# Dense layers with one plain fp32 product per weight block in place of three rounded ones

## The chip, the cores and the metric

The program runs on one core of one Trainium2 chip. The metric is the device time of one execution in microseconds (us). The kernel before took 1557.22, 1566.85 and 1562.05 us in three runs, median 1562.05. Runs of this kernel thus differ by about 5 us to either side, 0.3%.

## The reference, cut to what matters

Two layers of a small language model are computed for 256 prompt tokens and 8 x 4 sample tokens, 288 tokens in all (`T`), with model width 1024 (`D`). All inputs, weights and outputs are fp32.

```python
# even layer
(qa, ka, va), (qb, kb, vb) = split_even(rms_norm(h, norm_mix_even), w_in_even)   # 1024 -> 3072
h = h + merge_even(attention_a, attention_b, w_out_even)                          # 1024 -> 1024
h = h + swiglu(rms_norm(h, norm_ffn_even), w1_ffn, w3_ffn, w2_ffn)                # 1024 -> 2816 (twice) -> 1024
# odd layer
proj = einsum('btd,de->bte', rms_norm(h, norm_mix_odd), w_in_odd)                 # 1024 -> 4624
h = h + concat(hgrn_out, ssm_out) @ w_out_odd                                     # 1536 -> 1024
h = h + moe_swiglu(rms_norm(h, norm_ffn_odd), w_router, we1, we3, we2)            # 8 experts of 3584, top 2
```

The change concerns the dense products: `w_in_even`, `w_out_even`, `w1_ffn`, `w3_ffn`, `w2_ffn`, `w_in_odd` and `w_out_odd`. The expert products, the attention and the two recurrences are not touched.

## The kernel before, in words

Activations stand transposed: a chunk is 128 channels on the partitions by 288 tokens. A dense layer is a set of 128 x 128 weight tiles; each tile is the stationary operand of TensorE, a chunk of 288 tokens is the moving one, and the sum over chunks is kept in one PSUM bank for each 128 output channels. There are 24x8 such tiles in the query/key/value product, 8x8 in the even output product, 44x8 in the two upward FFN products, 22x8 in the downward one, 36x8 in the odd input product (its last 16 columns apart) and 12x8 in the odd output product: 1168 tiles.

Each tile is multiplied in three rounded passes. ScalarE copies half a weight block (128 x 2048 values) to the type fp32r, `w_hi` (`Split.round_hi`, L484), VectorE subtracts that from the block and gets the rest, `w_lo` (`Split.take_lo`, L490); the activations are split into `x_hi` and `x_lo` in the same way (`LateNorm`, `SplitInput`, `Hidden.round` and `Hidden.take`). TensorE then adds up w_hi x_hi, w_hi x_lo and w_lo x_hi (`Split.products`, L500, L501, L507; in other places L833 to L838, L1070, L1075, L1601 to L1604, L1702 to L1707, L1830 to L1835). The last 16 columns of `w_in_odd` are already multiplied as plain fp32, 8 matmuls on L1857, and so are the matmuls on L2637 (sums of squares in the SSM stage), L328 (sums for the norms), L234 (fillers) and the experts' on L3177 and L3193.

The weights come as blocks of 2 MB through a ring of three slots in SBUF. SyncE issues the loads (`Kernel.stream`, L270 to L281): a load waits for `freed` of the block that had the slot before. In the kernel before, `freed` is the VectorE instruction that made the last `w_lo` of the block, so that a slot is empty while TensorE still multiplies from the rounded copies.

The program is a row of stages (`k.stage()`): `stage_load_qkv`, `stage_attention`, `stage_out_even`, `stage_ffn_up`, `gemm_rows` (down), `stage_in_odd`, `stage_hgrn`, `stage_ssd`, `gemm_rows` (odd output), `stage_experts`. Between two stages all engines meet: none begins the next before each, SyncE too, has issued all of its own. Within a stage every engine follows its own written list, and waits on semaphores. In `stage_attention` some tiles of the even output product are put between the attention's own matmuls. The second attention's keys are loaded by SyncE into ring slot 2 at the end of `stage_load_qkv` (L912).

## Time and profile before

| what | value |
|---|---|
| median of three runs | 1562.05 us |
| span of the profiled execution, first to last instruction | 1559.3 us |
| instructions | 37417 |
| TensorE busy | 1529.4 us, 98% of the span |
| VectorE, ScalarE busy | 34%, 24% |
| expert products (L3177, L3193) busy | 567.5 and 299.4 us |

The profile gives the span of the profiled execution and no time of its own beside it; the median of the runs is 2.75 us above that span. An instruction of TensorE is recorded as a weight load (PEld) and a matmul (PE). A matmul's recorded duration holds the time until its last result is out, so matmuls that follow each other overlap in the record: what one costs is read from the distance of the starts, not from the duration. A plain fp32 matmul leaves two records of each kind, a rounded one leaves one.

### The profile page before, as it was taken

The numbers are of one execution on the slowest core, as the hardware profiler recorded it, in microseconds if no ns is written. First come the engines' busy times: TensorE is split into PE (matmuls) and PEld (weight loads), VectorE is DVE, ScalarE is ACT, GpSimd is POOL, SyncE is SP. The second block draws the span as 40 slices with busy tenths as digits, with TensorE's granted clock in tenths as the row PEclk, the third lists the DMA queues.
The fourth block names the chain that finished last, engine by engine and source line by source line (L and its number), as shares of the span: only waits on it lengthen the run. The fifth ranks groups of instructions, "written<-read, shape, count | busy, mean of one in ns | idle before, by whom it ended". The sixth has DMA issues, their size and how long they took to land.

```text
span 1559.3 us, 37417 instructions
## 1 busy us (share of the span) xinstructions
PE 1529.4 (98%) x16837; PEld 1138.0 (73%) x16837; DVE 530.6 (34%) x787; ACT 368.4 (24%) x560; POOL 44.9 (3%) x51
## 2 busy tenths in 40 slices
PE   9989999999999999999999999999999999999997
PEld 8976799999999967933766745736767546666665
DVE  6468656553569778441101011011011011010113
ACT  4248444442437486200000000000000000000001
POOL 0000000000000000000000000000000000000000
PEclk9999999999999999899999999999999999999999
DMA  9566635544354463599999999999999999999995
GB/s 352 205 228 212 201 124 172 183 162 144 130 172 176 157 162 104 196 418 420 355 395 415 413 406 416 400 418 415 404 415 417 405 414 417 400 415 412 410 415 222
DMA packets 144488, 479.44 MB, mean 307 GB/s; under 512 B 32184, under 2 KB 61632, under 8 KB 129747
## 3 DMA queue, kind: packets, MB, share of 16 engines
q1 hardware_dynamic: 141404, 469.07, 78.2%
q0 software_dynamic: 2064, 5.66, 0.9%
q8 instruction: 132, 2.16, 0.6%
q10 hardware_dynamic: 871, 2.42, 0.4%
q14 instruction: 17, 0.14, 0.0%
HBM read 463.55 MB, written 13.55 MB: 306 GB/s over the span
## 4 chain that ended last, share of the span: by engine, by line
PE 57%; DVE 0%; ACT 0%; issue 0%; DVEq 0%
PE ps L3177 37%; PE ps L3193 19%; PE ps L3153 0%; PE ps L3239 0%; PE ps L3221 0%; PE ps L3202 0%; PE ps L3227 0%; PE ps L3209 0%; DVE act L3397 0%; DVE act L3387 0%; DVE tail_rows L3387 0%; DVEq L3044 0%; ACT xn_tokens L3452 0%; DVE at_first L3274 0%; PE ps L3160 0%
## 5 line engine op out<-in xcount | busy, mean ns | idle before, releaser
L3177 PE MATMUL ps<-up_ring,item_x 128*32 128x448 f32 x6000 | 567.5, 539 | 0.0
L3177 PEld LDWEIGHTS ps<-up_ring,item_x 128*32 128x32 f32 x6000 | 305.2, 110 | 255.8 <-issue 157.6
L3193 PE MATMUL ps<-down_ring,hid_t 128*32 128x256 f32 x5376 | 299.4, 379 | 1.1
L3193 PEld LDWEIGHTS ps<-down_ring,hid_t 128*32 128x32 f32 x5376 | 231.0, 110 | 69.3 <-issue 10.0
L3359 DVE TENSOR_TENSOR hid<-hid,ps 128x1344 f32<-128x1344 f32 x16 | 24.9, 1554 | 661.9 <-PE ps L3177 660.5
L490 DVE TENSOR_TENSOR w_lo_dense<-ring,w_hi_dense 128x2048 fp32r<-128x2048 f32 x53 | 121.3, 2290 | 99.7 <-ACT w_hi_dense L484 99.6
L484 ACT CAST w_hi_dense<-ring 128x2048 fp32r<-128x2048 f32 x53 | 100.8, 1902 | 89.5 <-PE ps L507 82.0
L3437 ACT COPY item_y<-ps 128x512 f32<-128x512 f32 x8 | 4.7, 586 | 429.2 <-PE ps L3193 429.2
L1702 PE MATMUL ps<-x_hi_dense,w_hi_dense 128*128 128x288 f32 x352 | 94.8, 299 | 1.8 <-PEq L1589 1.8
L1703 PE MATMUL ps<-x_lo_dense,w_hi_dense 128*128 128x288 f32 x352 | 94.6, 295 | 0.0
L3433 ACT ACTIVATE hid<-ps 128x1344 f32<-128x1344 f32 x16 | 20.6, 1290 | 270.4 <-PE ps L3177 248.2
L500 PE MATMUL ps<-x_hi_dense,w_hi_dense 128*128 128x288 f32 x272 | 73.8, 299 | 0.0
L501 PE MATMUL ps<-x_lo_dense,w_hi_dense 128*128 128x288 f32 x272 | 73.6, 295 | 0.0
L1702 PEld LDWEIGHTS ps<-x_hi_dense,w_hi_dense 128*128 128x128 f32 x352 | 66.2, 188 | 2.0 <-issue 2.0
L1703 PEld LDWEIGHTS ps<-x_lo_dense,w_hi_dense 128*128 128x128 f32 x352 | 66.1, 188 | 0.1
L500 PEld LDWEIGHTS ps<-x_hi_dense,w_hi_dense 128*128 128x128 f32 x272 | 51.2, 188 | 0.5 <-issue 0.5
L501 PEld LDWEIGHTS ps<-x_lo_dense,w_hi_dense 128*128 128x128 f32 x272 | 51.1, 188 | 0.0
L1707 PE MATMUL ps<-x_hi_dense,w_lo_dense 128*128 128x288 f32 x352 | 50.4, 296 | 0.0
L500 PE MATMUL ps<-x_hi_hidden,w_hi_dense 128*128 128x288 f32 x176 | 49.0, 292 | 0.7 <-PEq L1682 0.7
L501 PE MATMUL ps<-x_lo_hidden,w_hi_dense 128*128 128x288 f32 x176 | 48.9, 295 | 0.0
L1707 PEld LDWEIGHTS ps<-x_hi_dense,w_lo_dense 128*128 128x128 f32 x352 | 48.0, 188 | 0.0
L500 PE MATMUL ps<-x_hi_qkv,w_hi_qkv 128*128 128x288 f32 x176 | 47.8, 297 | 0.0
(525 smaller groups left out, 1704.4 us busy)
## 6 DMA issues: line engine op xcount, KB each, us to landing
up_ring<-in_we_dram SPq DMA_DIRECT2D x250, 896.0 KB, 7.4
down_ring<-in_we_dram SPq DMA_DIRECT2D x112, 1024.0 KB, 10.8
ring<-in_w_ffn_dram SPq DMA_DIRECT2D x23, 1024.0 KB, 7.8
ring<-in_w_in_odd_dram SPq DMA_DIRECT2D x9, 2048.0 KB, 7.8
ring<-in_w_in_even_dram SPq DMA_DIRECT2D x5, 2048.0 KB, 15.8
ring<-in_w_ffn_dram SPq DMA_DIRECT2D x5, 2048.0 KB, 7.7
ring<-in_w_out_odd_dram SPq DMA_DIRECT2D x3, 2048.0 KB, 8.9
odd_layer<-in_we_dram SPq DMA_DIRECT2D x6, 896.0 KB, 14.3
```

Source lines behind the costliest of these rows:

```text
L484: act.copy(self.view(self.hi, h), raw).then_inc(*self.hi_done.up())
L490: dve.tensor_tensor(self.view(self.lo, h), self.halves[h][2], self.view(self.hi, h).bitcast(F32), ALU.subtract)\
L500: pe.matmul(out, hi[:, c, cols], x[0][:, r, :], start=first and c == 0, stop=False)
L501: pe.matmul(out, hi[:, c, cols], x[1][:, r, :], start=False, stop=False)
L1702: pe.matmul(hidden.bank(m, w), hi[:, c, w, :], x[0][:, c, :], start=c == 0, stop=False)
L1703: pe.matmul(hidden.bank(m, w), hi[:, c, w, :], x[1][:, c, :], start=False, stop=False)
L1707: mm = pe.matmul(hidden.bank(m, w), lo[:, c, w, :], x[0][:, c, :], start=False, stop=c == DC - 1)
L3177: mm = pe.matmul(k.ps[32 * q:32 * q + 32, 3 * w + g, 0:FW], xg[:, c, g, :], block_of[:, q, :], start=c == 0, stop=c == DC - 1, skip_group_ ...
L3193: mm = pe.matmul(k.ps[32 * q:32 * q + 32, 6 + g // 2, 256 * (g % 2):256 * (g % 2) + 256], hidT[:, 2 * r + j, g, :], block_of[:, j, 256 * q ...
L3359: dve.tensor_tensor(hid[:, :, :], hid[:, :, :], k.ps[:, 3:6, 0:FW], ALU.mult).then_inc(mult_done, 1)
L3433: act.activation(hid[:, :, :], k.ps[:, 0:3, 0:FW], ACT.Silu).then_inc(silu_done, 1)
L3437: act.copy(y[:, 0:2, :], k.ps[:, 6, :].rearrange("p (g d) -> p g d", g=2)).then_inc(y_copied, 1)
```

## The change

Every dense tile is one plain fp32 matmul, straight from the block in the ring and from one fp32 copy of the activations. The fp32r copies, their buffers and all instructions that made them are gone, and so are the waits on them. ScalarE still multiplies the activations by the norm's gain (`weigh_chunk`), once, to fp32.

The ring keeps three slots of 2 MB. A block is `freed` by the last matmul that reads it (`done` or `row_done`), since TensorE now reads the slot itself. `SLOT_OF` names the slot of each block; the last block of the odd output product has a buffer of its own. `w1_ffn` and `w3_ffn` come as blocks of 512 columns in turn, not as pairs of 256, so `stage_ffn_up` computes four tiles of the gate, then four of the other factor; `Hidden` takes, gates and multiplies them in fours. `gemm_rows` computes four chunks for all eight banks, then the next four, six at the end of the downward product. In the first stage SyncE issues block 3, with its wait, ahead of the tables for the later stages, and block 7 after the keys. In `stage_attention` 24 plain matmuls of the even output product (L840 of the changed kernel) stand where 36 rounded ones stood.

TensorE's list in the middle of `stage_ffn_up`, before: the end of one pair of tiles and the start of the next. Names of `x` are activations, of `w` the rounded weights.

```order
L1703 MATMUL ps<-x_lo_dense,w_hi1_dense 128x288
L1707 MATMUL ps<-x_hi_dense,w_lo1_dense 128x288 [waits lo_done]
L1707 MATMUL ps<-x_hi_dense,w_lo1_dense 128x288 x15
L1702 MATMUL ps<-x_hi_dense,w_hi0_dense 128x288 [waits scaled,hi_done]
L1703 MATMUL ps<-x_lo_dense,w_hi0_dense 128x288
```

The same place in the changed kernel, where one row of `x7` and the one ahead of it are the 8 matmuls of one output tile.

```order
L1404 MATMUL ps<-x_dense,ring 128x288 [waits taken,block_loaded1]
L1404 MATMUL ps<-x_dense,ring 128x288 x7
L1404 MATMUL ps<-x_dense,ring 128x288 [waits taken]
L1404 MATMUL ps<-x_dense,ring 128x288 x7
L1404 MATMUL ps<-x_dense,ring 128x288 [waits hidden_made,block_loaded2]
L1404 MATMUL ps<-x_dense,ring 128x288 x7
```

Three matmuls for each tile (48 for a pair of output tiles) have become one (16 for the pair), and the waits on rounding have become waits on the load of the block and on VectorE having emptied the bank.

SyncE's list at the end of `stage_load_qkv` and the start of the attention, before. `lo_done` counts VectorE's rests, L912 loads the keys.

```order
L279 DMA ring<-in_w_in_even_dram 128x8x512 [waits lo_done] x3
L279 DMA ring<-in_w_out_even_dram 128x8x512 [waits lo_done] x2
L912 DMA ring<-in_cache_win_k_dram 128x2x512 [waits lo_done]
L912 DMA ring<-in_cache_win_k_dram 128x2x512 x3
L779 UNCONDITIONAL_BRANCH
L977 UNCONDITIONAL_BRANCH [waits barrier_Pool_Activation_PE_DVE_SP_release]
```

And in the changed kernel, where `product_done` counts TensorE's finished tiles and L686 loads the keys.

```order
L279 DMA ring<-in_w_in_even_dram 128x8x512 [waits product_done] x2
L279 DMA ring<-in_w_out_even_dram 128x8x512 [waits product_done]
L686 DMA ring<-in_cache_win_k_dram 128x2x512 [waits product_done]
L686 DMA ring<-in_cache_win_k_dram 128x2x512 x3
L279 DMA ring<-in_w_out_even_dram 128x8x512 [waits product_done]
L581 UNCONDITIONAL_BRANCH
L747 UNCONDITIONAL_BRANCH [waits barrier_Pool_Activation_PE_DVE_SP_release]
```

The load of the keys now waits for the stage's last matmul, and five loads are issued between that and the meeting of the engines.

The diff, cut to its core:

```diff
-EARLY_SLOTS = 3
+RING = 3
+UP_PAIRS = -(-FF // WCOLS)
+OUT_EVEN, UP_FIRST = 6, 8
+DOWN_FIRST = UP_FIRST + 2 * UP_PAIRS
+IN_ODD_FIRST = DOWN_FIRST + -(-FC // 4)
+OUT_ODD_FIRST = IN_ODD_FIRST + 10
+
+
+SLOT_OF = [0, 1, 2, 0, 1, 2, 0, 1] + [(2, 0, 1)[n % 3] for n in range(OUT_ODD_FIRST + 2 - UP_FIRST)] + [5]
...
-        for n in range(FF // 256):
-            blocks.append((n, "pair", 256))
+        for n in range(UP_PAIRS):
+            blocks += [cols(i[name], WCOLS * n, min(WCOLS, FF - WCOLS * n)) for name in ("w1_ffn", "w3_ffn")]
...
+        for n in range(self.issued, upto):
+            at = SLOT_OF[n]
+            if at in SLOT_OF[:n]:
+                sp.wait_ge(*self.freed[max(m for m in range(n) if SLOT_OF[m] == at)])
+            loaded = self.count(f"block_loaded{at}")
+            sp.dma_start(self.slot(n), self.blocks[n][0]).then_inc(*loaded.up(16))
             self.landed[n] = loaded.sem, loaded.total
             self.issued = n + 1
...
-    def round_chunk(self, act, c, x):
-        act.mul(self.parts[0][:, c, :], x, self.gain(c)).then_inc(*self.rounded.up())
-
-    def take_chunk(self, dve, c, x):
-        dve.wait_ge(*self.rounded.at(self.lead + c + 1))
-        dve.scalar_tensor_tensor(self.parts[1][:, c, :], x, self.gain(c), self.parts[0][:, c, :].bitcast(F32),
-                                 ALU.mult, ALU.subtract).then_inc(*self.rest.up())
+    def weigh_chunk(self, act, c, x):
+        act.mul(self.x[:, c, :], x, self.k.vec[:, self.first + c:self.first + c + 1]).then_inc(*self.weighted.up())
 
     def await_chunk(self, pe, c):
         if self.lead + c >= 0:
-            pe.wait_ge(*self.rest.at(self.lead + c + 1))
+            pe.wait_ge(*self.weighted.at(self.lead + c + 1))
...
-class Split:
...
-    def round_hi(self, act, h):
-        if h >= len(self.halves):
-            return
-        n, first, raw, _ = self.halves[h]
-        if first:
-            act.wait_ge(*self.k.arrived(n))
-        if h >= (4 if self.own else 2):
-            act.wait_ge(*self.used(h - 2))
-        act.copy(self.view(self.hi, h), raw).then_inc(*self.hi_done.up())
-
-    def take_lo(self, dve, h):
-        if h >= len(self.halves):
-            return
-        self.await_hi(dve, h)
-        dve.tensor_tensor(self.view(self.lo, h), self.halves[h][2], self.view(self.hi, h).bitcast(F32), ALU.subtract)\
-           .then_inc(*self.lo_done.up())
-
-    def products(self, pe, out, h, cols, rows, x, first, last, source=None, lo_at=None):
-
-
-        hi, lo = self.view(self.hi, h), self.view(self.lo, h)
-        for c, r in enumerate(rows):
-            if source:
-                source.await_chunk(pe, r)
-            pe.matmul(out, hi[:, c, cols], x[0][:, r, :], start=first and c == 0, stop=False)
-            pe.matmul(out, hi[:, c, cols], x[1][:, r, :], start=False, stop=False)
-        if lo_at:
-            pe.wait_ge(*lo_at)
-        else:
-            self.await_lo(pe, h)
-        for c, r in enumerate(rows):
-            mm = pe.matmul(out, lo[:, c, cols], x[0][:, r, :], start=False, stop=last and c == len(rows) - 1)
-        return mm
...
+def gemm_rows(k, first, x, groups, hidden=None, late=None, norm=None, head=None, dta=None):
+
+
+
+    row_done, added = k.count("row_done"), k.count("residual_added")
+    order, last = ((2, 3, 6, 7, 0, 1, 4, 5) if hidden else range(DC)), groups[-1].stop - 1
+    in_time = DC - 2
+    with k.stage() as block:
+        for g, chunks in enumerate(groups):
+            for n in range(chunks.start // 4, -(-chunks.stop // 4)):
+                k.freed[first + n] = row_done.at(g + (DC if chunks is groups[-1] else 1))
+
+        @block.sync
+        def _(sp):
+            if head:
+                k.stream(sp, len(k.blocks))
+                dta["store_ssm"](sp)
+                head.load(sp)
+                sp.wait_ge(*dta["statep_stored"])
+            else:
+                k.stream(sp, IN_ODD_FIRST + 3)
+
+        @block.tensor
+        def _(pe):
+            for g, chunks in enumerate(groups):
+                for n in range(chunks.start // 4, -(-chunks.stop // 4)):
+                    pe.wait_ge(*k.arrived(first + n))
+                for m in (range(DC) if g else order):
+                    if hidden and g == 0 and m in (4, 5):
+                        pe.wait_ge(*hidden.made.at(m - 3))
+                    if norm and g == 0 and m in dta["sum_banks"]:
+                        pe.wait_ge(*norm.root.at(2))
+                    for c in chunks:
+                        if norm and m == 0 and c >= 4:
+                            pe.wait_ge(*norm.scaled.at(c - 3))
+                        mm = pe.matmul(k.ps[:, m, 0:T], k.slot(first + c // 4)[:, c % 4, P * m:P * m + P], x[:, c, :], start=c == 0, stop=c == last)
+                    if chunks is groups[-1] or m == (DC - 1 if g else order[-1]):
+                        mm.then_inc(*row_done.up())
+                    if head and chunks is groups[-1]:
+                        head.follow(pe, m)
...
-                k.stream(sp, 3)
+                k.stream(sp, 4)
                 sp.dma_start(k.core[:, START:], ins["core_tables"][:, START:]).then_inc(*k.count("tables_in").up(16))
                 sp.dma_start(k.attn[:, :], ins["attn_tables"]).then_inc(*k.count("tables_in").up(16))
...
-                k.stream(sp, 8)
+                k.stream(sp, 7)
                 sp.wait_ge(*k.freed[5])
                 load_window(k, sp, "cache_win_k", keys, 0, [k.count(f"keys_in{b}") for b in range(4)])
+                k.stream(sp, 8)
...
+                    for m in range(2):
+                        mm = pe.matmul(k.ps[:, m, 0:T], k.slot(0)[:, c, P * m:P * m + P], x[:, c, :], start=c == 0, stop=c == DC - 1)
+                        if c == DC - 1:
+                            mm.then_inc(*done.up())
...
                     if u == 3:
-                        out_hi((0, 1), (2, 3))
-                        pe.wait_ge(*lo_done.at(1))
-                        out_lo((0, 1), range(2))
+                        out_products((0, 1), (2, 3))
...
                     if u == 3:
-                        out_lo((0, 1), (2, 3))
+                        pe.wait_ge(*k.arrived(OUT_EVEN + 1))
+                        for half in range(2):
+                            pe.wait_ge(*keys_copied[half].at(4 * UNITS))
+                        out_products((5, 6), range(2))
...
                 pe.wait_ge(*copied.at(N_STEPS))
-                pe.wait_ge(*hi_done.at(3))
-                out_hi((2, 3), (0,))
-                out_hi((2,), (1,))
+                pe.wait_ge(*copied_late.at(sum(t for _, t, _ in steps)))
+                out_products((2, 3), range(2))
                 collect_s(UNITS - 1)
-                out_hi((3,), (1,))
-                out_hi((2, 3), (2,))
+                out_products((2, 3), (2, 3))
+                out_products((5, 6), (2, 3))
...
-            k.stream(sp, 8 + EARLY_SLOTS)
+            k.stream(sp, UP_FIRST + 3)
 
         @block.tensor
         def _(pe):
-            for m in range(4):
-                to, hi, lo = sp_.tile(k.ps[:, m, 0:T], m // 2, m % 2)
-                for c in range(4 if m < 2 else 3, DC):
-                    pe.matmul(to, hi(c), x.parts[0][:, c, :], start=False, stop=False, skip_group_check=True)
-                    pe.matmul(to, hi(c), x.parts[1][:, c, :], start=False, stop=False, skip_group_check=True)
-                for c in range(4 if m < 2 else 0, DC):
-                    mm = pe.matmul(to, lo(c), x.parts[0][:, c, :], start=False, stop=c == DC - 1, skip_group_check=True)
+            for m in range(DC):
...
+                for c in range(4 if m in begun else 0, DC):
+                    mm = pe.matmul(k.ps[:, m, 0:T], k.slot(OUT_EVEN + m // 4)[:, c, P * (m % 4):P * (m % 4) + P], k.act[:, c, :],
+                                   start=c == 0, stop=c == DC - 1, skip_group_check=True)
...
+    def take(self, dve, b):
+
+        if b >= 2:
+            dve.wait_ge(*self.made.at(4 * (b - 1)))
+        for j in range(self.tiles(b)):
+            dve.wait_ge(*self.done.at(8 * b + j + 1))
+            dve.tensor_tensor(self.one(b)[:, j, :], self.k.ps[:, j, 0:T], self.norm.rstd[:, :], ALU.mult).then_inc(*self.taken.up())
+
+    def gate(self, act, b):
+        for j in range(self.tiles(b)):
+            act.wait_ge(*self.taken.at(4 * b + j + 1))
+            act.activation(self.one(b)[:, j, :], self.one(b)[:, j, :], ACT.Silu).then_inc(*self.gated.up())
+
+    def scale(self, dve, b):
+        n = self.tiles(b)
+        one = self.one(b)[:, 0:n, :]
+        dve.wait_ge(*self.gated.at(4 * b + n))
+        dve.tensor_tensor(one, one, self.norm.rstd[:, :].unsqueeze(1).broadcast_to([P, n, T]), ALU.mult).then_inc(*self.scaled.up())
+
+    def multiply(self, dve, b):
+        for j in range(self.tiles(b)):
+            if b < UP_PAIRS - 1:
+                dve.wait_ge(*self.done.at(8 * b + 4 + j + 1))
+            dve.tensor_tensor(self.x[:, 4 * b + j, :], self.k.ps[:, 4 + j, 0:T], self.one(b)[:, j, :], ALU.mult).then_inc(*self.made.up())
...
+            for b in range(UP_PAIRS):
                 for w in range(2):
-                    for c in range(DC):
-                        if m == w == 0:
-                            norm.await_chunk(pe, c)
-                        pe.matmul(hidden.bank(m, w), hi[:, c, w, :], x[0][:, c, :], start=c == 0, stop=False)
-                        pe.matmul(hidden.bank(m, w), hi[:, c, w, :], x[1][:, c, :], start=False, stop=False)
-                sp_.await_lo(pe, m)
-                for w in range(2):
-                    for c in range(DC):
-                        mm = pe.matmul(hidden.bank(m, w), lo[:, c, w, :], x[0][:, c, :], start=False, stop=c == DC - 1)
-                mm.then_inc(*done.up())
-                if m == 1:
-                    norm.sum(pe, SUM)
+                    block_of = k.slot(UP_FIRST + 2 * b + w)
+                    pe.wait_ge(*k.arrived(UP_FIRST + 2 * b + w))
+                    for j in range(hidden.tiles(b)):
+                        if b:
+                            pe.wait_ge(*(hidden.made if w else hidden.taken).at(4 * (b - 1) + j + 1))
+                        elif 4 * w + j == SUM:
+                            pe.wait_ge(*norm.mean.at(1))
+                        for c in range(DC):
+                            if b == w == j == 0:
+                                norm.await_chunk(pe, c)
+                            mm = pe.matmul(k.ps[:, 4 * w + j, 0:T], block_of[:, c, P * j:P * j + P], x[:, c, :], start=c == 0, stop=c == DC - 1)
+                        mm.then_inc(*done.up())
```

## Rows read from the trace of the kernel before

**Rows 1.** The page: span, busy time of the engines, granted TensorE clock in 40 slices

```profile
span 1559.3 us, 37417 instructions
...
PE 1529.4 (98%) x16837; PEld 1138.0 (73%) x16837; DVE 530.6 (34%) x787; ACT 368.4 (24%) x560; POOL 44.9 (3%) x51
...
PEclk9999999999999999899999999999999999999999
```

**Rows 2.** The page: the chain that ended last, by engine

```profile
PE 57%; DVE 0%; ACT 0%; issue 0%; DVEq 0%
```

**Rows 3.** Stretches: window, its length, busy us (records) by engine, clock, DMA share, GB/s

```profile
213.50:425.50 212.00, 210.02 (x1581) 209.60 (x1580) 117.66 (x141) 90.25 (x91) 0.85 (x2) 1.00 0.47 155
457.50:533.00 75.50, 75.50 (x569) 75.50 (x568) 62.47 (x98) 45.64 (x63) 0.00 (x0) 1.00 0.47 168
...
700.00:1500.00 800.00, 798.90 (x10439) 497.55 (x10435) 71.57 (x59) 34.35 (x36) 40.72 (x42) 1.00 1.00 408
91.50:176.80 85.30, 77.71 (x706) 55.91 (x706) 68.16 (x121) 55.63 (x123) 0.00 (x0) 1.00 0.61 201
```

**Rows 4.** Groups by line and shape, records, busy us, mean ns: rounded FFN matmuls

```profile
L1702 PE MATMUL ps<-x_hi_dense,w_hi_dense 128*128 128x288 f32 x352 | 94.8, 299 | 1.8 <-PEq L1589 1.8
L1703 PE MATMUL ps<-x_lo_dense,w_hi_dense 128*128 128x288 f32 x352 | 94.6, 295 | 0.0
L1707 PE MATMUL ps<-x_hi_dense,w_lo_dense 128*128 128x288 f32 x352 | 50.4, 296 | 0.0
```

**Rows 5.** One line, L1857, then L2637: plain fp32 records, durations in ns

```profile
L1857 PE MATMUL ps<-residual,ring x16: 406/406/417, 453.1 to 456.8; 128*16 128x288 f32 x16
...
L2637 PEld LDWEIGHTS ps<-act,core x16: 186/190/190, 599.2 to 605.2; 128*128 128x128 f32 x16
L2637 PE MATMUL ps<-act,core x16: 406/406/510, 599.2 to 605.5; 128*128 128x288 f32 x16
```

**Rows 6.** TensorE in order of time: start, us until the last end, records

```profile
453.12 4.05 PE L1857 MATMUL ps<-residual,ring 128*16 128x288 f32 x16
...
599.24 1.24 PE L2637 MATMUL ps<-act,core 128*128 128x288 f32 x4 [0.53 <-ACT act L2869]
...
603.68 2.21 PE L2637 MATMUL ps<-act,core 128*128 128x288 f32 x8
```

**Rows 7.** Groups by line: rounding of weights on ScalarE and VectorE

```profile
L484 ACT CAST w_hi_dense<-ring 128x2048 fp32r<-128x2048 f32 x53 | 100.8, 1902 | 89.5 <-PE ps L507 82.0 <-PE ps L1707 4.0 <-PE ps L1835 1.8
...
L490 DVE TENSOR_TENSOR w_lo_dense<-ring,w_hi_dense 128x2048 fp32r<-128x2048 f32 x53 | 121.3, 2290 | 99.7 <-ACT w_hi_dense L484 99.6
```

**Rows 8.** What TensorE waited for: us in total, times, longest

```profile
PE ps L1702 <- PEq L1589: 1.8, 1, 1.8
PE ps L1830 <- PEq L652: 1.3, 1, 1.3
PE ps L500 <- PEq L1682: 0.7, 1, 0.7
```

**Rows 9.** Order of time around the end of the first stage, SyncE's queue and TensorE

```profile
81.98 1.91 SPq L912 DMA_DIRECT2D ring<-in_cache_win_k_dram  x4
...
89.72 0.82 PE L507 MATMUL ps<-x_hi_qkv,w_lo_qkv 128*128 128x288 f32 x5
91.51 0.24 PE L1163 MATMUL ps<-bias,attn 8*128 8x1 f32 x1 [0.97 <-PEq L779]
...
98.53 1.04 PE L1108 MATMUL ps<-core,ring 128*128 128x128 f32 x8
```

**Rows 10.** Loads by SyncE: number, KB each, median us from issue to landing

```profile
ring<-in_w_in_even_dram SPq DMA_DIRECT2D x5, 2048.0 KB, 15.8
ring<-in_w_ffn_dram SPq DMA_DIRECT2D x5, 2048.0 KB, 7.7
...
ring<-in_cache_win_k_dram SPq DMA_DIRECT2D x8, 512.0 KB, 9.2
```

645 lines of the change are left out of this document (147 added, 498 removed).

## The prediction, made before the changed kernel was run

> **What bounds the kernel now.** I read the page first: TensorE is busy for 1529.4 of 1559.3 us, at the full clock in nearly every slice, and VectorE and ScalarE for 34% and 24% [rows 1]. The chain that ended last is TensorE's with next to nothing of the others [rows 2]; its idle time is 29.9 us in the whole span. So what TensorE issues sets the time, and work taken from the other two engines brings nothing unless TensorE waits for it. The stretches by window then show two regimes. From 213.5 to 533 us, the FFN and the odd input product, TensorE is issued without a gap and the DMA engines are busy for 0.47 of the time; in the experts, from 700 to 1500 us, both TensorE and DMA are full [rows 3]. The experts' instructions are the same in both kernels, so that part should keep its length. The dense part is where the time moves.
>
> **Cost of a rounded matmul.** A duration of 295 to 299 ns [rows 4] is latency. The distance of starts is 212.0 us / 1581 = 0.1341 us in the FFN stretch and 75.5 / 569 = 0.1327 in the next [rows 3]; I take 0.134. A weight tile has three: 0.402 us. All 1168 tiles: 3504 x 0.134 = 469.5 us, which go.
>
> **Cost of a plain matmul.** The kernel has plain fp32 matmuls of the same 288 columns. The 8 instructions on L1857 left 16 records, so each is two [rows 5]. The 16 take 4.05 us to the last end, of which the last one's latency is 0.406: (4.05 - 0.406) / 15 = 0.243 us from start to start [rows 6]. L1857 loads only 16 columns of weights. L2637 loads 128, as the changed matmuls do, at 190 ns a load [rows 5]. Its 8 records give (2.21 - 0.406) / 7 = 0.258 and its 4 give (1.24 - 0.406) / 3 = 0.278 [rows 6]. Both fit one gap of 0.347 at the start, where the tile shape changes, and 0.243 for each further record (0.347 + 6 x 0.243 = 1.805; 0.347 + 2 x 0.243 = 0.833). In the changed stages the shape does not change, so I take 0.243 and keep 0.258 as the upper end. A plain tile then costs 0.486 us against 0.402. All tiles: 1168 x 2 x 0.243 = 567.6 us (602.7 at 0.258). **The difference is +98 us** (up to +133).
>
> **Rounding work on ScalarE and VectorE.** The largest groups are 53 casts of 1902 ns and 53 subtractions of 2290 ns, 100.8 and 121.3 us [rows 7]. They go, at a gain of nothing: both engines waited for TensorE in between, and it had no gap [rows 3]. With this cover gone nothing is exposed, since the work itself is gone.
>
> **The ring.** A block of 2 MB now lasts 32 x 0.486 = 15.6 us and its successor in the slot is asked for two blocks, 31 us, ahead of its use. Landing takes 7.7 us, and 15.8 us in the first stage [rows 10]. The later release of the slots costs nothing; DMA at 0.47 has room.
>
> **Ends of stages.** SyncE's loads behind the last matmul hold up the meeting of the engines. At the end of the first stage the four loads of the keys take 1.91 us, 0.48 each, and one of a weight block follows; TensorE ended at 90.54 and began again at 91.51 [rows 9]. Now five issues, 2.4 us, lie in that gap of 0.97: +1.5 us. The keys were issued 8.6 us ahead of TensorE's end and are first read 8.0 us behind it, at 98.53; in the changed kernel they get about 9.5 us, against a median landing of 9.2 [rows 9, 10], so nothing more is due, and at worst, at the 15.8 us of the slowest loads there, 6.3. At the next three boundaries TensorE idled 1.8, 0.7 and 1.3 us [rows 8]. There VectorE's and ScalarE's rounding goes, but one or two issues of 0.48 us behind the last matmul come: -0.5 in sum, between -3.8 (all idle gone) and +2 (four issues on top).
>
> **Attention.** 24 plain tiles, 11.7 us, take the place of 36 rounded matmuls, 4.8 us; this +6.9 is in the sum above. But in the 85.3 us of that stretch TensorE is not busy for 7.6 [rows 3], since the softmax chain on ScalarE and VectorE is in the way, and these lose their casts. So part of the plain tiles falls into time that was idle. Bounds 0 and -7.6; I take -2, nearer to 0, because most of those waits lie ahead of the tiles.
>
> **Sum:** 98 + 1.5 - 0.5 - 2 = +97 us. On the profiled span 1559.3 this is 1656; on the median of the runs, 1562.05, it is **1659 us**.
>
> **A rule that speaks against the change.** What the rows show is that a load of 128 plain columns takes 190 ns and yet a record follows the other in 0.243 us, so loads run beside matmuls [rows 5, 6]. The Trainium skill (TensorE: Matmul & The Clock Gate, Part 3) says that a weight load overlaps a running matmul only where the row groups differ; here every tile uses all rows, and the loads would be exposed. By that the changed kernel would come out as in the first rival below, and the rows speak against it.
>
> **Rivals.**
> (a) Weight loads are not hidden in a long stream, and every record costs what the first of a stretch on L2637 does, 0.347 us. 2336 x 0.347 = 810.6, less 469.5: +341, 1903 us. Against it: 15 of 16 gaps on L1857 and all further ones on L2637. Chance 0.03.
> (b) The distance is 0.258 on average, by small stalls at the waits that now stand ahead of every 8 matmuls: +133 in place of +98, 1694 us. For it: the mean of L2637's longest run [rows 6]. Against: the rounded stream has waits too and shows 0.134 throughout. Chance 0.07.
> (c) Loads come too late, the keys above all, since SyncE's release of slots now hangs on TensorE: +7 or so for the keys' lost lead, 1666 us. It decides when landing takes over 9.5 us. Chance 0.05.
> (d) Faster than before: a plain tile costs one record's time, not two. Then 1168 x 0.243 = 283.8 us replace 469.5: -186, 1376 us. It decides below 0.402 us a tile, 0.201 a record. Against it: 8 instructions of L1857, 16 records, and 3.64 us for 15 gaps [rows 5, 6]. This is also the rival by which the change would not do what it says, trading three passes for one. Chance 0.02. The Trainium skill (Perfetto Trace Analysis, Engine Utilization) gives half the output rate for FP32_LOW_HIGH; read as the rate of a whole product that is this rival, and read as the rate of each of two records it is the forecast, which is how the rows have it.
> Everything idle in TensorE, 29.9 us, would not make up for +98, so no gain on the other engines turns the sign.
>
> **Numbers.** The forecast has a chance of 0.82, with 0.01 for a cost so near break-even that nothing can be measured. Its own range is from 1644 (98 - 7.6 - 3.8, and 5 us for the spread of the runs) to 1675 (the worst keys, +2 at the boundaries, no gain in the attention, 5 us of spread). Towards (b), which ends at 1694, I reach to 1690; (a), (d) and the last part of (b) are left out. Range 1644 to 1690. About 1%, 16 us, is what a measurement of this kernel tells from no change: slower 0.97, same 0.01, faster 0.02.
>
> **What the profile of the changed kernel would show.** The matmuls on L1404, 352 tiles, should have 704 records of 406 ns and starts 0.243 us apart, 171 us in all for the two upward products. TensorE should stay above 97% busy, at the full clock; VectorE and ScalarE should lose at least the 121.3 and 100.8 us of [rows 7]. The gap behind the first stage should grow from 1.0 to about 2.5 us, with SyncE's issues in it. The first experts' matmul should begin some 97 us later, and the experts should take as long as now. Starts 0.26 us apart or more make (b) or (a) true; waits of TensorE for the ring or the keys, (c); one record for each tile, (d). If the experts' part changes by more than 5 us, I have missed something that reaches behind the dense part.

## The result, and the profile after

| | before | after |
|---|---|---|
| median (lowest to highest) of 4 runs each | 1560.36 (1557.22 to 1566.85) us | 1658.97 (1658.63 to 1666.41) us |
| ratio, 95% interval | | 1.0639 (1.0592 to 1.0686) |

The change makes the kernel slower by 6.4%, 98.6 us between these medians. The forecast was 1659 us, in a range of 1644 to 1690. The profiled execution of the changed kernel is its slowest, 1666.41 us with a span of 1664.3; the other three have spans of 1656.5 to 1657.0. What sets it apart is the mean granted clock of TensorE: 0.992, against 0.998 in the other three.

The page of the changed kernel, span, busy times, clock by slice and chain, which answer to [rows 1, 2]:

```profile
span 1664.3 us, 34703 instructions
PE 1633.9 (98%) x15669; PEld 1092.2 (66%) x15669; DVE 345.8 (21%) x636; ACT 217.4 (13%) x446; POOL 45.0 (3%) x51
PEclk9999999999999999997999999999999999999999
PE 54%; DVE 0%; ACT 0%; issue 0%; DVEq 0%
```

TensorE is as full as before, and longer; VectorE lost 184.8 us and ScalarE 151.0, and nothing came of it. The groups of TensorE's instructions that answer to [rows 4] and to the experts' rows, and then what the view of one line says of L1404:

```profile
L1404 PE MATMUL ps<-x_dense,ring 128*128 128x288 f32 x704 | 171.1, 406 | 0.8 <-PEq L1305 0.8
L1404 PEld LDWEIGHTS ps<-x_dense,ring 128*128 128x128 f32 x704 | 133.7, 190 | 38.1 <-issue 1.3
L2822 PE MATMUL ps<-up_ring,item_x 128*32 128x448 f32 x6000 | 567.7, 539 | 0.0
L2838 PE MATMUL ps<-down_ring,hid_t 128*32 128x256 f32 x5376 | 299.6, 379 | 1.1
```

```profile
L1404 PE MATMUL ps<-x_dense,ring x704: 406/406/481, 222.2 to 393.2; 128*128 128x288 f32 x176
```

704 records start between 222.2 and 393.2: 171.0 / 703 = 0.2432 us apart, with weight loads of 190 ns running beside them. The experts' groups have not moved.

Windows by stage show where the time went (columns: start and end of the window, its length; busy time and count of PE, PEld, DVE, ACT, POOL; granted clock; DMA share; GB/s). First the kernel before: attention, even output product, upward products, downward product, odd input product, the odd output product with the router behind it (606.7 to 667.4 us), and the experts.

```profile
91.50:177.10 85.60, 77.71 (x706) 55.94 (x707) 68.16 (x121) 55.66 (x124) 0.00 (x0) 1.00 0.61 201
177.10:199.80 22.70, 20.96 (x156) 20.73 (x157) 13.15 (x18) 9.24 (x11) 0.00 (x0) 1.00 0.88 279
199.80:342.00 142.20, 141.52 (x1059) 141.22 (x1059) 84.93 (x112) 63.82 (x71) 0.00 (x0) 1.00 0.50 163
342.00:413.10 71.10, 69.78 (x529) 69.58 (x529) 30.32 (x28) 26.07 (x21) 0.00 (x0) 1.00 0.46 163
413.10:535.00 121.90, 121.09 (x894) 117.77 (x895) 90.03 (x145) 63.87 (x81) 0.89 (x3) 1.00 0.41 141
606.70:667.40 60.70, 60.30 (x452) 54.66 (x452) 30.80 (x55) 20.31 (x33) 0.00 (x0) 0.89 0.66 221
667.40:1559.30 891.90, 882.03 (x11620) 545.64 (x11616) 106.07 (x128) 42.35 (x53) 40.72 (x42) 1.00 0.99 401
```

The same stages of the changed kernel:

```profile
108.90:201.70 92.80, 85.97 (x719) 61.36 (x719) 61.13 (x113) 49.32 (x114) 0.00 (x0) 0.98 0.73 248
201.70:222.20 20.50, 19.66 (x81) 15.14 (x81) 3.64 (x8) 3.79 (x8) 0.00 (x0) 1.00 0.30 104
222.20:394.50 172.30, 171.46 (x707) 134.07 (x707) 29.57 (x53) 15.46 (x29) 0.00 (x0) 1.00 0.39 134
394.50:481.50 87.00, 85.56 (x352) 66.73 (x353) 4.42 (x10) 3.21 (x6) 0.00 (x0) 1.00 0.31 110
481.50:628.00 146.50, 145.65 (x608) 111.90 (x608) 50.30 (x125) 33.73 (x64) 0.92 (x3) 1.00 0.42 145
699.80:769.30 69.50, 68.31 (x356) 49.98 (x356) 14.13 (x42) 7.49 (x22) 0.00 (x0) 0.92 0.64 224
769.30:1664.30 895.00, 884.75 (x11620) 524.33 (x11616) 106.05 (x128) 42.35 (x53) 40.81 (x42) 0.99 0.98 397
```

In the same order: +7.2, -2.2, +30.1, +15.9, +24.6, +8.8, +3.1. The first stage, before these, took 77.7 us from TensorE's first product to its end and now takes 93.8: +16.1. The five stages of whole dense products (first, upward, downward, odd input, odd output) hold 1104 of the 1168 tiles and grew by 95.5 us in sum, where 1104 x 0.084 = 92.7 was forecast. TensorE's waits in the changed kernel (total, times, longest) answer to [rows 8, 9], and SyncE's queue shows what lies in the first:

```profile
PE ps L930 <- PEq L581: 3.0, 1, 3.0
PE ps L1512 <- PEq L487: 1.5, 1, 1.5
PE ps L515 <- PEq L1381: 0.8, 1, 0.8
PE ps L1404 <- PEq L1305: 0.8, 1, 0.8
```

```profile
105.94 1.91 SPq L686 DMA_DIRECT2D ring<-in_cache_win_k_dram  x4
107.89 0.47 SPq L279 DMA_DIRECT2D ring<-in_w_out_even_dram  x1
```

All five issues, 105.94 to 108.36, stand behind TensorE's last matmul and inside its gap of 3.0 us, which was 0.97.

### The profile page after: what moved, and what is told of

Its sections match the earlier page's. It is cut to its first block, busy times and chain, and to the rows that moved or that the text cites. A ratio compares the mean times of both kernels' runs of the same rounds, so it can differ in the third digit from the quotient of the medians.

```text
span 1664.3 us, 34703 instructions
## 1 busy us (share of the span) xinstructions
PE 1633.9 (98%) x15669; PEld 1092.2 (66%) x15669; DVE 345.8 (21%) x636; ACT 217.4 (13%) x446; POOL 45.0 (3%) x51
## 4 chain that ended last, share of the span: by engine, by line
PE 54%; DVE 0%; ACT 0%; issue 0%; DVEq 0%
PE ps L2822 34%; PE ps L2838 18%; PE ps L2884 1%; PE ps L2798 0%; PE ps L2866 0%; PE ps L240 0%; PE ps L2872 0%; PE ps L2847 0%; PE ps L2854 0%; DVE act L3042 0%; DVE act L3032 0%; DVE tail_rows L3032 0%; DVEq L2689 0%; ACT xn_tokens L3097 0%; PE ps L2805 0%
## 5 line engine op out<-in xcount | busy, mean ns | idle before, releaser
L2822 PEld LDWEIGHTS ps<-up_ring,item_x 128*32 128x32 f32 x6000 | 272.0, 110 | 289.2 <-issue 243.8
L1404 PE MATMUL ps<-x_dense,ring 128*128 128x288 f32 x704 | 171.1, 406 | 0.8 <-PEq L1305 0.8
L1404 PEld LDWEIGHTS ps<-x_dense,ring 128*128 128x128 f32 x704 | 133.7, 190 | 38.1 <-issue 1.3
L1532 PE MATMUL ps<-x_dense,ring 128*128 128x288 f32 (+1 forms) x560 | 136.5, 406 | 0.0
L1532 PEld LDWEIGHTS ps<-x_dense,ring 128*128 128x128 f32 (+1 forms) x560 | 104.7, 187 | 31.3 <-issue 0.9
L515 PE MATMUL ps<-hidden,ring 128*128 128x288 f32 x352 | 85.6, 406 | 0.8 <-PEq L1381 0.8
L649 PE MATMUL ps<-x_qkv,ring 128*128 128x288 f32 x352 | 85.7, 406 | 0.0
L515 PEld LDWEIGHTS ps<-hidden,ring 128*128 128x128 f32 x352 | 66.8, 190 | 19.6 <-issue 1.3
L649 PEld LDWEIGHTS ps<-x_qkv,ring 128*128 128x128 f32 x352 | 66.9, 190 | 18.5
L3006 DVE STREAM_TRANSPOSE hid_t<-hid 128x1344 f32<-128x1344 f32 x16 | 40.9, 2558 | 0.5
```

The lines of the kernel that those rows point to most:

```text
L515: mm = pe.matmul(k.ps[:, m, 0:T], k.slot(first + c // 4)[:, c % 4, P * m:P * m + P], x[:, c, :], start=c == 0, stop=c == last)
L649: mm = pe.matmul(k.ps[:, m % 8, 0:T], k.slot(m // 4)[:, c, P * (m % 4):P * (m % 4) + P], x[:, c, :], start=c == 0, stop=c == DC - 1)
L1404: mm = pe.matmul(k.ps[:, 4 * w + j, 0:T], block_of[:, c, P * j:P * j + P], x[:, c, :], start=c == 0, stop=c == DC - 1)
L1532: mm = pe.matmul(k.ps[0:rows, p % 7, 0:T], w[:, c, col:col + rows], x[:, c, :], start=c == 0, stop=c == DC - 1)
L2822: mm = pe.matmul(k.ps[32 * q:32 * q + 32, 3 * w + g, 0:FW], xg[:, c, g, :], block_of[:, q, :], start=c == 0, stop=c == DC - 1, skip_group_ ...
L3006: dve.transpose(hidT[:, JN * n:JN * n + JN, :, :].rearrange("p j g t -> p g j t"), hid[:, :, :].rearrange("p g (r j) -> p g j r", r=GROUP) ...
```

## Experiments

Each ran beside the kernel before on its chip; times of different chips are compared by their ratios to it. Medians of before there: 1565.02 us (twice, plain with rounding, two passes, even output apart), 1562.47 (the three on columns, keys) and 1566.61 (the three with the rest moved).

**Is the price that of the passes alone?** The kernel before with all its rounding, and one plain matmul of `w_hi` and `x_hi` for the three rounded ones in 1104 of 1168 tiles. The cut shows `Split.products`; the same is done in `stage_ffn_up`, and TensorE still waits for each rest.

```diff
-            pe.matmul(out, hi[:, c, cols], x[0][:, r, :], start=first and c == 0, stop=False)
-            pe.matmul(out, hi[:, c, cols], x[1][:, r, :], start=False, stop=False)
...
-            mm = pe.matmul(out, lo[:, c, cols], x[0][:, r, :], start=False, stop=last and c == len(rows) - 1)
+            mm = pe.matmul(out, hi[:, c, cols].bitcast(F32), x[0][:, r, :].bitcast(F32), start=first and c == 0, stop=last and c == len(rows) - 1)
```

> The kernel before with all its rounding, waits and ring kept, but one plain fp32 matmul of w_hi and x_hi in place of the three passes in 1104 of the 1168 tiles (all but those written out in the first tiles of stages and in the even output product); the products with x_lo and w_lo are left out, the copies are still made. Theory 1 (the price is that of the passes alone): 1104 x (0.485 - 0.402) = +92 us, the same share of the change's +99 as 1104 has of 1168; the removal of rounding and the new order of the ring bring nothing. Theory 2 (the change also gained from the removal of rounding, and plain tiles really cost more): this one is slower than the changed kernel, over +105. Theory 3 (part of the price is the later release of the slots): clearly less than +92, under +80.

Measured: 1654.65 us, ratio 1.0592 (1.0563 to 1.0621), 1565 x 0.0592 = +93, with 88 to 97 as its interval (+90 between the medians). The forecast for these tiles is 1104 x 0.084 = +93. So the arithmetic of TensorE alone makes the loss, without ring, boundaries or SyncE; and with plain matmuls the rounding costs nothing beyond these 5 us of noise.

**Do columns set the cost of a plain record?** The changed kernel, upward products on 128 of the 288 columns.

```diff
-  mm = pe.matmul(k.ps[:, 4 * w + j, 0:T], block_of[:, c, P * j:P * j + P], x[:, c, :], start=c == 0, stop=c == DC - 1)
+  mm = pe.matmul(k.ps[:, 4 * w + j, 0:128], block_of[:, c, P * j:P * j + P], x[:, c, 0:128], start=c == 0, stop=c == DC - 1)
```

> The changed kernel with the 352 plain tiles of the two upward FFN products on 128 of the 288 tokens; the other columns are left out, loads of weights are the same. Theory 1 (a plain record costs its columns, 2 cycles each at 2.4 GHz plus some 2.5 ns, with the weight load hidden): 128 columns give 0.109 us a record, 704 x (0.2425 - 0.109) = -94 us. Theory 2 (the weight load of 190 ns is close behind and becomes the bound): 0.19 us a record, -37 us. Between them: the load takes turns in part.

Measured: 1569.73 us, ratio 1.0043 (1.0011 to 1.0075). The lines of L1404 in its trace (shortest/median/longest, first and last start):

```profile
L1404 PEld LDWEIGHTS ps<-x_dense,ring x704: 186/192/192, 222.6 to 301.6; 128*128 128x128 f32 x176
L1404 PE MATMUL ps<-x_dense,ring x704: 272/275/348, 222.7 to 301.7; 128*128 128x128 f32 x176
```

79.0 / 703 = 0.1124 us apart, so 160 columns are 0.1308 us, 0.82 ns each, and 288 of them make 0.235 of the 0.243. The columns set the cost at 288. Whether they still do at 128 is not shown: the weight loads there are recorded without a gap (TensorE's load side is busy for 79.0 of 79.4 us), and if they held the records back, a column would cost a little more than 0.82 ns, at most 0.2432 / 288 = 0.84. A load of 192 ns every 0.112 us must run beside the matmuls. The Trainium skill (TensorE: Matmul & The Clock Gate, Part 3) says in its list of what overlaps that this happens only for different row groups; here each tile uses all rows, so the trace disagrees with that sentence. The same part also names a background weight buffer as a second way to pull a load ahead, and that would fit the trace. Rival (a) is out.

**The same for the rounded passes**, at 256 and at 128 columns, in all three passes of the upward products of the kernel before. For 256, the first of three lines:

```diff
-  pe.matmul(hidden.bank(m, w), hi[:, c, w, :], x[0][:, c, :], start=c == 0, stop=False)
+  pe.matmul(hidden.bank(m, w)[:, 0:256], hi[:, c, w, :], x[0][:, c, 0:256], start=c == 0, stop=False)
```

> The kernel before with its 1056 rounded passes of the upward FFN products on 256 of the 288 tokens. A pass takes 0.134 us where 288 columns at 2.4 GHz are 0.120. Theory 1 (columns set the cost, one cycle each): 32 columns fewer give 1056 x 0.0133 = -14 us, 0.120 us a pass. Theory 2 (the weight loads, 188 ns each and overlapping, set the distance of 0.134): no change in the pass, 0 us.

> The same with 128 of the 288 tokens. Theory 1 (columns alone): 0.0535 to 0.067 us a pass, 1056 x 0.067 = -71 us or more, as far as the rounding of 6.4 us a half on VectorE does not come onto the path (it takes 2.29 us, and a half then lasts 3.2). Theory 2 (weight loads set it): 0.134 us, 0. Between: a floor of the load at some 0.11 us gives -25 us.

256 columns: 1560.83 us, ratio 0.9984 (0.9949 to 1.0018): nothing gained. It seemed that columns don't count; that was a wrong reading. A run of 11 passes, of which the last one's latency is 0.28 us, and ScalarE's casts in this run:

```profile
249.77 1.46 PE L1707 MATMUL ps<-x_hi_dense,w_lo_dense 128*128 128x256 f32 x11
243.36 1.90 ACT L484 CAST w_hi_dense<-ring 128x2048 fp32r<-128x2048 f32 x1
249.42 1.90 ACT L484 CAST w_hi_dense<-ring 128x2048 fp32r<-128x2048 f32 x1
255.48 1.90 ACT L484 CAST w_hi_dense<-ring 128x2048 fp32r<-128x2048 f32 x1
```

The passes are (1.46 - 0.28) / 10 = 0.118 us apart, so they did get cheaper, and 48 of them need 5.7 us. But the casts are 6.06 us apart, and the stage took 134.6 us, 22 x 6.06 = 133.3 and a little. Something else had become the bound; the next experiments name it. Of the 7.6 us that the stage lost, 4.5 came back at once: TensorE's wait behind it grew from 0.7 to 5.2 us.

128 columns: 1768.71 us, ratio 1.1302 (1.1255 to 1.1349), and no theory had it. Its windows of the upward and the downward products, and its experts' groups:

```profile
203.90:430.00 226.10, 226.07 (x1058) 225.60 (x1058) 84.90 (x111) 64.73 (x70) 0.00 (x0) 0.50 0.31 103
430.00:502.00 72.00, 71.03 (x528) 70.83 (x528) 30.01 (x28) 26.02 (x20) 0.00 (x0) 0.98 0.45 161
```

```profile
L3177 PE MATMUL ps<-up_ring,item_x 128*32 128x448 f32 x6768 | 641.8, 540 | 4.7 <-issue 4.7
L3193 PE MATMUL ps<-down_ring,hid_t 128*32 128x256 f32 x6048 | 337.3, 379 | 3.1 <-issue 1.9
```

Two things mix. The experts had other work, 6768 and 6048 records instead of 6000 and 5376, presumably because the left-out columns changed the routing: 74.3 + 37.9 = 112 us that say nothing of the passes. And the upward products ran at the lower clock, 1.2 GHz, all the way: 226.1 us instead of 142.2. The clock fell within 0.5 us of the stage's first pass, which stands behind a gap of 1.8 us, and came back when the passes of 288 columns did. The gap alone is not the cause, since the kernel before has the same one and keeps its clock. Plain matmuls of 128 columns (above) kept 2.4 GHz. So the stage as a whole gives no cost at full clock. Its first passes, at 204.05, 204.16, 204.27 and 204.38 us, are 0.11 us apart; that is the distance of plain records of 128 columns too, and from then on it is 0.21.

**Is the rounding well covered?** The kernel before with each cast and each rest of the weights done twice, the second waiting for the first.

```diff
+        act.copy(self.view(self.hi, h), raw).then_inc(*once.up())
+        act.wait_ge(*once.all())
         act.copy(self.view(self.hi, h), raw).then_inc(*self.hi_done.up())
...
+        dve.tensor_tensor(self.view(self.lo, h), self.halves[h][2], self.view(self.hi, h).bitcast(F32), ALU.subtract).then_inc(*once.up())
+        dve.wait_ge(*once.all())
```

> The kernel before with each cast of half a weight block (ScalarE, 1.90 us) and each subtraction (VectorE, 2.29 us) made twice in a row, the second waiting for the first; TensorE's matmuls are the same. Theory 1 (TensorE's issue alone sets the time, rounding is hidden): both engines have room, 16 tiles of three passes take 6.4 us against 3.8 and 4.6 us of rounding, so +0 to +6 us, the 6 from the starts of stages where the first halves are not ahead. Theory 2 (rounding is partly on the path, and the change was meant to gain from its going): some 69 casts and 70 subtractions more are 131 and 160 us of work; a tenth of it on the path would give +13 to +16, all of it +131 or more.

Measured: 1719.14 us, ratio 1.0985 (1.0967 to 1.1004), +154 us. My theory of ample room failed, though VectorE and ScalarE are busy for 34% and 24% [rows 1]. Two lines of its waits, and the clock of its upward products (218.6 us instead of 142.2):

```profile
PE ps L1708 <- ACT w_hi_dense L487: 43.8, 19, 3.3
PE ps L513 <- DVE w_lo_dense L496: 26.7, 15, 3.1
```

```profile
221.20:439.80 218.60, 174.61 (x1058) 169.31 (x1058) 128.79 (x126) 100.79 (x89) 0.00 (x0) 0.85 0.31 98
```

**One pass less.** The kernel before without the product of the weights' rest and the rounded activations in 1104 tiles; the rest is still made, and TensorE still waits for it. The line that goes, in `Split.products`:

```diff
-            mm = pe.matmul(out, lo[:, c, cols], x[0][:, r, :], start=False, stop=last and c == len(rows) - 1)
```

> The kernel before without the pass w_lo x_hi in the same 1104 tiles; the rounding is all still made, the product is left out. A direct price of one rounded pass. Theory 1 (a pass costs 0.134 us, and TensorE's issue sets the time): 1104 x 0.134 = -148 us. Rival: with two passes for 16 tiles in 4.3 us, VectorE (2.29 us a half and up to 2 us of its other work) comes onto the path, and the gain is smaller, -110 to -140. If a pass really costs 0.1225 us and the rest is weights taking turns, -135.

Measured: 1494.55 us, ratio 0.9549 (0.9533 to 0.9565): -70 where TensorE lost 1104 x 0.134 = 148. Its longest waits in sum are of the same kind:

```profile
PE ps L1703 <- ACT w_hi_dense L484: 24.2, 18, 1.8
PE ps L505 <- DVE w_lo_dense L490: 9.8, 9, 2.3
```

What joins the last three runs is a loop in the upward products. One turn in the kernel before, ScalarE's queue, then VectorE's:

```profile
258.40 0.44 ACT L1657 ACTIVATE hidden_pair<-hidden_pair 128x288 f32<-128x288 f32 x1 [2.72 <-DVE hidden_pair L1652]
259.50 0.43 ACT L1667 CAST x_hi_hidden<-hidden_pair 128x288 fp32r<-128x288 f32 x1 [0.65 <-DVE hidden_pair L1663]
259.84 1.90 ACT L484 CAST w_hi_dense<-ring 128x2048 fp32r<-128x2048 f32 x1
265.90 1.90 ACT L484 CAST w_hi_dense<-ring 128x2048 fp32r<-128x2048 f32 x1
```

```profile
259.02 0.45 DVE L1663 TENSOR_TENSOR hidden_pair<-hidden_pair 128x288 f32<-128x288 f32 x1
261.77 2.29 DVE L490 TENSOR_TENSOR w_lo_dense<-ring,w_hi_dense 128x2048 fp32r<-128x2048 f32 x1 [2.31 <-ACT w_hi_dense L484]
263.98 0.81 DVE L1652 TENSOR_TENSOR hidden_pair<-ps,rstd_dense 128x288 f32<-128x288 f32 x2
```

Cast (ScalarE), rest (VectorE), scaling (VectorE), gate (ScalarE), product (VectorE), rounding (ScalarE), next cast: each starts within 0.2 us of the end of the one before it in this list (the gate behind the first of the two scalings), and TensorE is not among them. A turn is 265.90 - 259.84 = 6.06 us, against TensorE's 48 x 0.134 = 6.40 for the same half block. So the room was 0.34 us of 6.40. Where the loop had run ahead, a cast waited for TensorE to give a buffer back; 8 of the 22 casts did so, for 4.0 us in sum. With two passes (4.3 us) and with 256 columns (5.7 us) the loop is the bound at 6.06; doubled it is 6.06 + 1.93 + 2.33 = 10.32, and the casts of that run start at 335.97 and 346.29: 10.32.

**Break the loop.** VectorE takes the rest behind the scaling and the product, in the kernel with two passes, in the one with double rounding, and in the kernel before.

```diff
-                if m >= 1:
-                    sp_.take_lo(dve, m + 2)
                 dve.wait_ge(*done.at(m + 1))
...
                 hidden.multiply(dve, m)
+                if m >= 1:
+                    sp_.take_lo(dve, m + 2)
```

> The kernel before with two rounded passes per tile (the product of the rest of the weights with the rounded activations is left out in 1104 of 1168 tiles), and one thing moved: in the up stage VectorE takes the rest of the half block's weights behind the scaling and the product of the pair, where it stood ahead of them. In the run with two passes the casts of the up stage stood 6.06 us apart, though TensorE needs 32 x 0.134 = 4.3 us for a half block. Theory 1 (a loop of ScalarE and VectorE sets those 6.06: cast 1.90, rest 2.29, scaling 0.82, gate 0.45, product 0.45, rounding 0.43, each waiting for the one before, with TensorE outside of it): moved, the longest chain is VectorE's own 0.82 + 0.45 + 0.45 + 2.29 = 4.0, so a half block takes 4.3 to 4.6, the up stage 95 to 101 instead of 131.5, and the time is 30 to 37 below that of the run with two passes: 1458 to 1465 us, 0.93 to 0.94 of the time before. Theory 2 (casts wait for TensorE to give back a buffer, or for the ring): the order on VectorE changes nothing, 1490 to 1497.

> The kernel before with cast and rest of each half block of weights done twice, and in the up stage VectorE's rest moved behind the scaling and the product of the pair. In the run with both done twice a half block of the up stage took 10.32 us. Theory 1 (the loop: 6.06 plus a second cast 1.93 plus a second rest 2.33 = 10.32): moved, VectorE's own chain is 4.6 + 1.7 = 6.3 and TensorE's 6.4, so a half block takes 6.5 to 6.8 and the time falls by 74 to 84 from 1719, to 1635 to 1645. Theory 2 (the engines are slowed by each other, or the low clock behind the waits is the cause and not the loop): at most 25 less, 1694 to 1719.

> The kernel before, whole, with nothing changed but the place of VectorE's rest in the up stage (behind the scaling and the product of the pair). Theory 1 (TensorE's three passes, 6.40 us per half block, stand above the loop's 6.06, so taking the loop away frees nothing): the time of before within 3 us. Theory 2 (the thin room of 0.34 us per half block already costs something, some waits of each half block hide in TensorE's queue): 3 to 8 us less.

| | upward products before and after the move | total |
|---|---|---|
| two passes | 131.5, 100.3 us | 1456.09 us, 0.9283 (0.9239 to 0.9328) |
| rounding twice | 218.6, 149.0 us | 1646.41 us, 1.0498 (1.0448 to 1.0548) |
| three passes | 142.2, 143.0 us | 1560.47 us, 0.9963 (0.9939 to 0.9987) |

Casts of the moved kernel with two passes now wait for TensorE, 4.3 us apart:

```profile
243.46 1.91 ACT L484 CAST w_hi_dense<-ring 128x2048 fp32r<-128x2048 f32 x1 [1.06 <-PE ps L1704]
247.78 1.91 ACT L484 CAST w_hi_dense<-ring 128x2048 fp32r<-128x2048 f32 x1 [1.11 <-PE ps L1704]
```

Moving one instruction takes 38.5 us from the one kernel (1494.55 to 1456.09) and 72.7 from the other (1719.14 to 1646.41), or 42 and 76 by the ratios. In the traces the stage itself gives 31.2 and 69.6 of that, and the wait behind it 4.9 and 7.0. So the loop is shown. The measured times lie within 2 us of the two forecast ranges.

The loop is not all of it. With two passes and the loop broken, 37 of the 148 us are still missing, and with double rounding 80 us of the 154 remain. In the first of these traces TensorE still waits 11.5 us for rests in other stages, and 4.8 and 3.3 us at two boundaries that had 1.8 and 1.3; in the second it waits 28.7 us for rests and 9.0 at a boundary. The mean clock is lower too, 0.986 and 0.980 against some 0.993 in the kernel before on that chip.

With three passes the stage is no shorter, as theory 1 has it. The whole kernel was 5.8 us faster by its ratio, which lies in theory 2's range of 3 to 8, but the clock can account for it: the median run had 0.997, the kernel before on that chip 0.993, and there 14.6 us lie between a run at 0.999 (1558.56) and one at 0.988 (1573.16), some 5 us for 0.004. The kernel with two passes and the rest moved is faster than both kernels of the change, but leaves out one of the three products.

**The keys' loads** of the changed kernel, issued in the attention instead of at the end of the first stage:

```diff
-                sp.wait_ge(*k.freed[5])
-                load_window(k, sp, "cache_win_k", keys, 0, [k.count(f"keys_in{b}") for b in range(4)])
-                k.stream(sp, 8)
...
+                load_window(k, sp, "cache_win_k", keys, 0, keys_in)
+                k.stream(sp, 8)
```

> The changed kernel with the four loads of the attention's first keys and the load of weight block 7 issued by SyncE at the start of the attention instead of at the end of the first stage, so that they no longer hold up the meeting of the engines. Theory 1 (the gap of 3.0 us is SyncE's five issues, and the keys have time): the gap falls to about 1 us, TensorE's first read of the keys comes 8.6 us after the stage's start against a landing of 7.5, total -2 us. Theory 2 (the keys are late, rival (c) of the prediction): TensorE waits for them, and the 2 us are given back or more.

Measured: 1663.61 us, ratio 1.0648 (1.0611 to 1.0684), no gain. The gap behind the first stage fell from 3.0 to 1.0 us, and a new wait came in the attention:

```profile
PE ps L873 <- ACT k_tokens L1172: 4.0, 2, 3.7
ACT k_tokens L1172 <- DMA out_dram<-k_tokens: 5.0, 1, 5.0
```

SyncE's issues do set that gap, as theory 1 has it. The keys were not late, though: TensorE's first matmuls on them, at 114.09 us, have no wait ahead of them, so theory 2 fails too. What TensorE waits for is a copy by ScalarE into the buffer `k_tokens`, and that copy waits for the stores of the buffer's old contents, which SyncE issues from 112.2 us on and which end by 124.33. In the changed kernel they are issued from 115.6 us on and nothing waits for them. That they take longer because the keys, the weight block and they are now under way together is likely and not shown. Besides, the clock from 125 to 202 us was 0.94 here and 1.00 in the changed kernel, so the total says little of the move itself.

**Does the attention hide plain tiles?** The changed kernel with all 64 tiles of the even output product behind the attention.

```diff
-                    for c in chunks:
+                    for c in ():
...
-    begun = (0, 1, 2, 3, 5, 6)
+    begun = ()
```

> The changed kernel with the 24 plain tiles of the even output product that stood among the attention's matmuls moved back into the stage of that product, which now has all 64. Theory 1 (they fill time in which TensorE would wait for the softmax chain: my -2 us for the attention, and more): the time rises by what was hidden, +2 to +7 us against the changed kernel; the attention gets shorter by less than 11.6 us. Theory 2 (they stand fully on the path, as the two traces suggest, where the attention grew by 7.2 us for 6.9 us more of matmuls): no change against the changed kernel within 1 us, the attention shorter by 11.6.

Measured: 1675.09 us, ratio 1.0703 (1.0675 to 1.0731), by the ratios some 10 us more than the changed kernel, where +2 to +7 was expected. The intervals of the two ratios overlap, and its runs had mean clocks of 0.989 to 0.994, so the total can't tell 7 from 10. Its attention and its even output product:

```profile
109.20:200.00 90.80, 78.63 (x670) 54.07 (x670) 61.10 (x113) 49.46 (x114) 0.00 (x0) 0.93 0.75 253
200.00:233.80 33.80, 32.97 (x128) 25.27 (x128) 3.63 (x8) 3.76 (x7) 0.00 (x0) 0.95 0.19 63
```

With 11.7 us of tiles less the attention is shorter by only 2.0 us. Its clock is lower, which costs up to 90.8 x 0.07 = 6.4 us against 92.8 x 0.02 = 1.9, so at full clock it would be shorter by 2.0 to 6.5. Of the 11.7 us, 5.2 to 9.7 fill waits of the softmax chain. The busy times speak for the low end. TensorE is not busy for 90.8 - 78.6 = 12.2 us here and for 92.8 - 86.0 = 6.8 in the changed kernel, 5.4 less; and with the clock's 6.4 and 1.9 us taken off, its busy times differ by 11.8, the tiles' own cost.

## Why the prediction was right, by its steps

- **Plain record**: 0.243 forecast, 0.2432 measured, at full clock in every dense stage. **Rounded pass**: 0.134, as the run with rounding kept confirms (+93 forecast and measured).
- **Rounding's removal is worth nothing**: right, and for a thinner reason than I gave. I argued from busy shares, from both engines waiting for TensorE, and from TensorE having no gap. The last holds; the busy shares say nothing of room; and the waits I had misread, since VectorE's rests waited for ScalarE's casts, 99.6 of 99.7 us [rows 7], and in the upward products ScalarE waited mostly for VectorE. Any change that had made TensorE's work cheaper, a true gain of passes, would have been forecast wrong by up to half, as the run with two passes was.
- **Ring**: TensorE has no wait for a weight block in the trace; the DMA share in the upward products fell from 0.50 to 0.39.
- **First boundary**: forecast +1.5, measured 3.0 - 0.97 = +2.0. **The next three**: 3.8 before [rows 8], 0.8 + 0.8 + 1.5 = 3.1 now, -0.7 against -0.5.
- **Attention**: forecast 6.9 - 2 = +4.9, measured +7.2. TensorE's idle time there fell from 7.9 to 6.8 us, so 1.1 was hidden, not 2. Its busy time rose by 8.3 instead of 6.9, and the window's clock of 0.98, which costs up to 92.8 x 0.02 = 1.9, accounts for the rest. The 5.4 us above are more than 1.1 because the 36 rounded matmuls had filled part of the same waits before; how much, no run shows.
- **Experts**: forecast as before, measured +3.1, the first expert's matmul 101.9 us later (769.3 against 667.4) instead of 97. Of the first, about 2.4 are the clock, which is at half until about 774, as the windows below show. Of the second, up to 1.9 are the clock in the attention and 0.5 the first boundary; the other 2.5 are spread over the stages. Around the router the clock falls in both kernels (0.89 and 0.92 over the windows above).

```profile
752.00:758.00 6.00, 4.81 (x37) 4.15 (x36) 4.08 (x15) 4.71 (x16) 0.00 (x0) 0.97 0.11 17
758.00:774.00 16.00, 16.00 (x108) 5.42 (x111) 4.37 (x12) 1.48 (x4) 0.00 (x0) 0.50 0.90 372
```

In 752 to 758 TensorE had 1.2 us of waits and matmuls of few columns; then it runs at half speed for 16 us and loses 8. That is about the distance of this execution (span 1664.3, mean clock 0.992) from the other three (1656.5 to 1657.0, 0.998, against a forecast of 1656); they left no trace to show it in.

That 1659 forecast met 1658.97 measured is luck in its last digits. It stood on 1562.05 with +97, and the medians differ by 98.6. At like clocks the difference is nearer to 100: runs of the kernel before at 0.998 took 1558.88 and 1559.31 us, those of the changed kernel at 0.998 took 1658.63 to 1659.13.

**The rivals.** (a), 0.347 a record, and (b), 0.258, are excluded by 0.2432; (c) by the absence of waits for ring and keys; (d) by 704 records for 352 tiles. The Trainium skill (Perfetto Trace Analysis, Engine Utilization) gives half the rate for FP32_LOW_HIGH; the trace agrees with it as the rate of each of the two records, 0.82 ns a column.

## What to carry to other kernels

Price a change of arithmetic by TensorE's start-to-start distance in a long stretch of the same shape: three rounded passes of 0.134 us beat one plain product of 2 x 0.243. Before calling work on another engine hidden, follow one turn of the loop it stands in, across engines and in queue order, and compare its length with TensorE's; two engines at 34% and 24% were 0.34 us a turn from being the bound. The Trainium skill (Perfetto Trace Analysis, Identifying the Most-Contended Engine) takes occupancy as a fair measure of how close VectorE and ScalarE are to their roofline; the loop here, 6.06 of 6.40 us, shows that it does not measure how much work can be added to them.

## What the runs showed of the hardware that I had not expected

- Waits of TensorE cost twice. With rounding done twice the mean clock of the upward products was 0.85, with a wait of 43.8 / 19 = 2.3 us in most half blocks: TensorE was idle for 218.6 - 174.6 = 44.0 us and its busy time rose from 141.5 to 174.6. With the loop broken (149.0 us for the same instructions) the clock was 0.97 and the busy time 145.8.
- Rounded passes of 128 columns, issued without a gap, ran at 1.2 GHz for 226 us; plain ones of 128 columns at 2.4 GHz. Why is open.
- A plain record costs 0.82 to 0.84 ns a column, 0.243 us at 288 columns and 0.112 at 128, although each has a weight load recorded at 190 to 192 ns. Rounded passes take 0.134 us at 288 columns, 0.118 at 256 and, in the few that ran at full clock, 0.11 at 128. What sets the 0.11 for both kinds is open.
